# Attention scores of two layers read from q and k in two 64-row tiles

**Profiler page.** The page is one execution under the profiler, slowest core; times in us unless marked ns, Lnnn a source line. Parts: engine busy times, 40 slices in busy tenths (PEclk is TensorE's granted clock), DMA queues, the critical chain, the costliest instruction groups (busy, mean ns, idle before and its releaser), DMA issues.

```text
span 1000.7 us, 15785 instructions
## 1 busy us (share of the span) xinstructions
PE 914.8 (91%) x5704; PEld 700.9 (70%) x5704; DVE 478.4 (48%) x844; ACT 414.2 (41%) x889; POOL 69.1 (7%) x121
## 2 busy tenths in 40 slices
PE   2999999989999999889895899999989999888895
PEld 1576666767667777655684788888868888766784
DVE  0543232212277777466634824252366565456924
ACT  3421212102166656455626622242255555446623
POOL 0000000000111110021003000000010000110002
PEclk8799999989989999999898899999999999999999
DMA  9845654655410103197323122434201101488422
GB/s 340 322 166 187 233 196 142 209 212 189 126 43 22 42 21 126 57 328 258 137 84 134 38 101 74 180 108 145 64 22 43 40 23 43 149 296 268 171 85 105
DMA packets 71716, 138.35 MB, mean 138 GB/s; under 512 B 4592, under 2 KB 22256, under 8 KB 71536
## 3 DMA queue, kind: packets, MB, share of 16 engines
q1 hardware_dynamic: 68976, 127.15, 37.5%
q0 software_dynamic: 2688, 10.49, 2.7%
HBM read 121.37 MB, written 16.25 MB: 138 GB/s over the span
## 4 chain that ended last, share of the span: by engine, by line
PE 82%; DMA 5%; DVE 4%; ACT 4%; issue 3%; SPq 2%; POOL 0%; DVEq 0%; ACTq 0%
PE bank L1528 18%; PE bank L1530 18%; PE bank L1529 18%; PE bank L1831 3%; PE bank L1692 3%; PE bank L1587 3%; PE bank L1569 2%; PE bank L1743 2%; PE bank L1709 2%; PE bank L1700 2%; PE bank L1846 2%; DMA arena<-in_mod_w_a 2%; PE bank L1542 1%; PE bank L1754 1%; PE bank L1792 1%
## 5 line engine op out<-in xcount | busy, mean ns | idle before, releaser
L1528 PE MATMUL bank<-w_parts,h_parts 128*128 128x512 f32 x640 | 257.7, 403 | 7.2 <-DVE h_parts L1111 3.6
L1530 PE MATMUL bank<-w_parts,h_parts 128*128 128x512 f32 x640 | 251.7, 393 | 0.0
L1529 PE MATMUL bank<-w_parts,h_parts 128*128 128x512 f32 x640 | 251.4, 393 | 0.0
L719 ACT ACTIVATE w_parts<-arena 128x1024 fp32r<-128x1024 f32 x64 | 67.4, 1054 | 213.2 <-PE bank L1530 200.1
L1528 PEld LDWEIGHTS bank<-w_parts,h_parts 128*128 128x128 f32 x640 | 121.6, 190 | 44.5 <-issue 14.1
L1105 DVE TENSOR_TENSOR w_parts<-arena,w_parts 128x1024 fp32r<-128x1024 f32 x64 | 78.2, 1222 | 129.8 <-ACT w_parts L719 129.4
L1530 PEld LDWEIGHTS bank<-w_parts,h_parts 128*128 128x128 f32 x640 | 121.4, 190 | 26.4
L1529 PEld LDWEIGHTS bank<-w_parts,h_parts 128*128 128x128 f32 x640 | 121.7, 190 | 23.7
L1528 PE MATMUL bank<-h_parts,w_parts 128*128 128x320 f32 x256 | 90.0, 351 | 0.8 <-ACT arena L809 0.8
L1530 PE MATMUL bank<-h_parts,w_parts 128*128 128x320 f32 x256 | 79.4, 310 | 0.0
L1529 PE MATMUL bank<-h_parts,w_parts 128*128 128x320 f32 x256 | 79.3, 310 | 0.0
(11 more groups left out here) (159 smaller groups left out, 1237.6 us busy)
## 6 DMA issues: line engine op xcount, KB each, us to landing
arena<-in_w_in_a SPq DMA_DIRECT2D x32, 512.0 KB, 5.8
arena<-in_mod_w_b SPq DMA_DIRECT2D x24, 512.0 KB, 4.7
arena<-in_mod_w_a SPq DMA_DIRECT2D x4, 2048.0 KB, 15.6
arena<-in_mod_w_kv SPq DMA_DIRECT2D x16, 512.0 KB, 5.2
arena<-in_cache_a_k SPq DMA_DIRECT2D x8, 1024.0 KB, 7.0
arena<-in_cache_a_v SPq DMA_DIRECT2D x8, 1024.0 KB, 6.4
arena<-in_w_kv_b SPq DMA_DIRECT2D x16, 512.0 KB, 3.5
arena<-in_w_in_b SPq DMA_DIRECT2D x16, 512.0 KB, 3.8
```

Of the source, the lines that this page charges most:

```text
L719: nc.scalar.activation(whl[:, n % 2, 0, :], wraw[n % 2], ACT.Copy).then_inc(s_whi, 1)
L1528: mm(out, ah, wh, start=start, stop=False)
L1529: mm(out, ah, wl, start=False, stop=False)
L1530: return mm(out, al, wh, start=False, stop=stop)
```

**Timings so far.**

| What | us |
|---|---|
| median of three runs | 1003.0 (1002.16 to 1004.92) |
| span of the profiled execution | 1000.7 |
| TensorE busy in it | 914.8 |
| VectorE busy | 478.4 |
| ScalarE busy | 414.2 |
| score products of layer a, busy (L1692) | 47.7 |
| score products of layer b, busy (L1831) | 43.6 |
| GpSimd busy | 69.1 |

**Computes.**

```python
z = jnp.einsum('bqhd,bkhd->bhqk', q, k, preferred_element_type=jnp.float32) * (SB_HEAD_DIM ** -0.5)
mask = k_pos[None, :] < q_pos[:, None]
...
s = jnp.einsum('bqhcd,bkhcd->bhcqk', q, k, preferred_element_type=jnp.float32) * (DA_HEAD_DIM ** -0.5)
mask = (k_pos[None, :] // CHUNK) <= (q_pos[:, None] // CHUNK)
```

**Modification.** The scores read a head's 64 rows of q and of k directly: two products of 64 rows, one in partitions 0 to 63 and one in 64 to 127, are issued one behind the other, and both masks after them. In layer a this makes groups of two units, issued in front of every second transpose; layer b already had two per step. The copies of q and v on GpSimd, their zeros and their semaphores go. TensorE's two attention loops are written out. The samples' key buffers move into the space of `qz`: the first one of layer a and the second one of layer b are loaded earlier.

```diff
-        qz = cut(WR, 8, b=2, h=2, n=NC)
         AT = cut(KN, 0, h=2, j=NT, q=NC)
-        vst = cut(KN, 16, b=2, j=NT, n=P)
...
-        kc = [cut(RD, 8 * b, k=PK, n=D) for b in range(2)]
+        kc = [cut(WR, 8, k=PK, n=D), cut(RD, 8, k=PK, n=D)]
...
-        sbeta, sstay, sex = (cut(WR, 8 + 2.25 * b, g=2, n=KEYS) for b in range(3))
+        sbeta, sstay, sex = (cut(RD, 2.25 * b, g=2, n=KEYS) for b in range(3))
...
-        kcb = [cut(WR, 0, k=PK, n=D), cut(RD, 0, k=PK, n=D)]
+        kcb = [cut(WR, 8 * b, k=PK, n=D) for b in range(2)]
...
-            sp.wait_ge(s_stored["av"], 32)
-            sp.wait_ge(a_vst, HEAD + PAIRS)
             load_k(0, 0)
-            load_k(1, 1)
             sp.wait_ge(s_glo[0], HEAD + PAIRS)
             load(SL * YA)
             load(SL * YA + 1)
-            sp.wait_ge(a_or, HEAD + PAIRS)
+            sp.wait_ge(s_stored["av"], 32)
+            sp.wait_ge(a_av, HEAD + PAIRS)
+            load_k(1, 1)
             sp.wait_ge(s_stored["ak"], 32)
             load_v(0, 0)
             load_v(1, 1)
@@ -537,6 +534,8 @@
             for n in range(SL * B0 + 2, SL * YB):
                 load(n)
             gates(1, SL * YB)
+            sp.wait_ge(c_kt, HEAD + 4 * NSEQ)
+            sp.dma_start(kcb[1], caches["bk"][1]).then_inc(d_k[1], 16)
             sp.wait_ge(s_glo[1], HEAD + PAIRS)
...
-            def stage_q(p, b, src, done, scores, per):
-
-                pool.wait_ge(scores, p * per + (HEAD - per))
-                for h in range(2):
-                    rows = slice(HD * h, HD * (h + 1))
-                    nc.gpsimd.tensor_copy(qz[rows, b, h, :], src[rows, p, 0:SEQ]).then_inc(done, 1)
-                    pool.wait_ge(done, p * 2 + (HEAD + h + 1))
...
-            pool.wait_ge(s_mu, SL * YA)
-            for b in range(2):
-                zero(qz[HD:P, b, 0, :])
-                zero(qz[0:HD, b, 1, :])
-            wait_stage_read(pool, "q1a")
-            pool.wait_ge(s_stored["ak"], 32)
-            with pool.Fori(0, PAIRS // 2) as it:
-                for b in range(2):
-                    p = it * 2 + b
-                    stage_q(p, b, qT, a_qz, a_z, 8)
-                    pool.wait_ge(a_av, p + (HEAD - 1))
-                    nc.gpsimd.tensor_copy(vst[:, b], v[:, 0:NT, bass.ts(p, P)]).then_inc(a_vst, 1)
-                    pool.wait_ge(a_vst, p + (HEAD + 1))
...
 
             act.wait_ge(a_or, HEAD + PAIRS)
+            act.wait_ge(s_stored["av"], 32)
             read_k(ktc, c_kt, c_krA, 0, 0)
             sig_s(0)
             with act.Fori(0, NSEQ // 2 - 1) as it:
@@ -1681,16 +1650,18 @@
             pe.wait_ge(s_maskb, 1)
...
             wait_chunk_read(pe, YA - 1)
...
-            pe.wait_ge(s_zero, 4)
-
-            def scores_a(p, b, u):
-                h, q = UNITS[u]
-                w = P * (q + 1)
-                if u < 2:
-                    pe.wait_ge(a_qz, p * 2 + (HEAD + u + 1))
-                pe.wait_ge(a_sig, p * 8 + (HEAD + u - 3))
-                mm(ps[u % 4][:, 0:w], qz[:, b, h, P * q:P * (q + 1)], kT[:, p, 0:w], start=True, stop=True)
-                mm(ps[u % 4][:, P * q:w], identb, mask_sb, start=False, stop=True, skip_group_check=True).then_inc(a_z, 1)
+
+            def scores_a(p, two):
+
+                for u in (2 * two, 2 * two + 1):
+                    h, q = UNITS[u]
+                    rows, w = slice(HD * h, HD * (h + 1)), P * (q + 1)
+                    pe.wait_ge(a_sig, p * 8 + (HEAD + u - 3))
+                    mm(ps[u % 4][:, 0:w], qT[rows, p, P * q:P * (q + 1)], kT[rows, p, 0:w], start=True, stop=True)
+                for u in (2 * two, 2 * two + 1):
+                    q = UNITS[u][1]
+                    mm(ps[u % 4][:, P * q:P * (q + 1)], identb, mask_sb, start=False, stop=True, skip_group_check=True)\
+                        .then_inc(a_z, 1)
 
             def turn_a(p, u):
                 h, q = UNITS[u]
@@ -1700,38 +1671,32 @@
                     last = tp(ps[4 + u % 2][:, P * j:P * (j + 1)], beta[:, u % 4, P * j:P * (j + 1)], ident)
                 last.then_inc(a_t, 1)
 
-            def values_a(p, b):
+            def values_a(p):
                 pe.wait_ge(a_at, p * 8 + (HEAD + 8))
-                pe.wait_ge(a_vst, p + (HEAD + 1))
                 pe.wait_ge(a_or, p + HEAD)
                 for j in range(NT):
                     for h in range(2):
-                        last = mm(ps[6][HD * h:HD * (h + 1), P * j:SEQ], vst[:, b, j, HD * h:HD * (h + 1)],
+                        last = mm(ps[6][HD * h:HD * (h + 1), P * j:SEQ], v[:, j, P * p + HD * h:P * p + HD * (h + 1)],
                                   AT[:, h, j, P * j:SEQ], start=j == 0, stop=True, skip_group_check=True)
                 last.then_inc(a_av, 1)
...
             def pair_a(p, b, more):
-                for u in range(4):
-                    scores_a(p, b, u + 4)
+                for u in range(8):
+                    if u % 2 == 0 and u < 4:
+                        scores_a(p, 2 + u // 2)
+                    elif u % 2 == 0 and more:
+                        scores_a(p + 1, u // 2 - 2)
                     turn_a(p, u)
                     gate(0, p, b, u)
-                for u in range(4):
-                    if more:
-                        scores_a(p + 1, 1 - b, u)
-                    turn_a(p, u + 4)
-                    gate(0, p, b, u + 4)
-                values_a(p, b)
-
-            for u in range(4):
-                scores_a(0, 0, u)
+                values_a(p)
+
+            scores_a(0, 0)
+            scores_a(0, 1)
             for idx in range(len(HALVES[1])):
                 turn("q2a", idx)
             wait_stage_read(pe, "q2a")
-            with pe.Fori(0, PAIRS // 2 - 1) as it:
-                for b in range(2):
-                    pair_a(it * 2 + b, b, True)
-            pair_a(PAIRS - 2, 0, True)
-            pair_a(PAIRS - 1, 1, False)
+            for p in range(PAIRS):
+                pair_a(p, p % 2, p + 1 < PAIRS)
...
-            def scores_b(p, b, u):
+
+            def scores_b(p, u):
                 q = NT - 1 - u
                 w = P * (q + 1)
-                if u == 0:
-                    pe.wait_ge(b_qz, p * 2 + (HEAD + 2))
                 pe.wait_ge(b_p, p * (2 * NT) + (HEAD + 2 * u - 2))
                 for c in range(2):
-                    mm(ps[2 * (u % 2) + c][:, 0:w], qz[:, b, c, P * q:P * (q + 1)], kbT[:, p, 0:w], start=True, stop=True)
+                    rows = slice(HD * c, HD * (c + 1))
+                    mm(ps[2 * (u % 2) + c][:, 0:w], qbT[rows, p, P * q:P * (q + 1)], kbT[rows, p, 0:w], start=True, stop=True)
+                for c in range(2):
                     last = mm(ps[2 * (u % 2) + c][:, P * q:w], identb, mask_da, start=False, stop=True, skip_group_check=True)
                 last.then_inc(b_s, 1)
 
...
-            scores_b(0, 0, 0)
-            scores_b(0, 0, 1)
+            scores_b(0, 0)
+            scores_b(0, 1)
...
-            with pe.Fori(0, PAIRS // 2 - 1) as it:
-                for b in range(2):
-                    pair_b(it * 2 + b, b, True)
-            pair_b(PAIRS - 2, 0, True)
-            pair_b(PAIRS - 1, 1, False)
+            for p in range(PAIRS):
+                pair_b(p, p % 2, p + 1 < PAIRS)
```

More of the change, by code:

```diff
@@ L300, in build @@
         s_ghi, s_glo, s_g, s_gr = ([sem(f"g_{n}_{l}") for l in "ab"] for n in ("w_high", "w_low", "projected", "read"))
-        a_qz, a_vst, a_z, a_sig, a_ex, a_mul, a_t, a_at, a_av, a_or = (sem("a_" + n) for n in (
-            "q_staged", "v_staged", "z_ready", "sigmoids", "scanned", "a_ready", "t_ready", "at_ready", "o_ready", "o_read"))
+        a_z, a_sig, a_ex, a_mul, a_t, a_at, a_av, a_or = (sem("a_" + n) for n in (
+            "z_ready", "sigmoids", "scanned", "a_ready", "t_ready", "at_ready", "o_ready", "o_read"))
         c_kt, c_krA, c_krV, c_q, c_z, c_sig, c_ex, c_mul, c_t, c_at, c_av, c_or, c_ot, c_od = (sem("c_" + n) for n in (
@@ L308, in build @@
         c_k, c_v, c_vn = ([sem(f"c_{n}_in{b}") for b in range(2)] for n in ("k", "v", "vnew"))
-        b_qz, b_s, b_mx, b_nb, b_p, b_rc, b_c1, b_w, b_t, b_wt, b_o, b_or = (sem("b_" + n) for n in (
-            "q_staged", "s_ready", "max", "neg_max", "p_ready", "reciprocal", "coefficient", "w_ready", "t_ready",
+        b_s, b_mx, b_nb, b_p, b_rc, b_c1, b_w, b_t, b_wt, b_o, b_or = (sem("b_" + n) for n in (
+            "s_ready", "max", "neg_max", "p_ready", "reciprocal", "coefficient", "w_ready", "t_ready",
             "wt_ready", "o_ready", "o_read"))
@@ L562, in load_vb @@
                 sp.dma_start(vnewb[b][0:NEW], bv_rows[s].rearrange("q (c n) -> q c n", c=2)).then_inc(d_vn[b], 16)
-            load_kb(1, 1)
             load_vb(0, 0)
@@ L601, in _ @@
         def _(pool):
-            for s in (a_qz, a_vst, c_q, b_qz, d_q):
+            for s in (c_q, d_q):
                 pool.sem_inc(s, HEAD)
@@ L663, in _ @@
             residual(0)
-            pool.wait_ge(c_t, HEAD + 2 * NSEQ)
-            for b in range(2):
```

(24 more changed lines are left out.)

**Estimate beforehand.** The prediction took TensorE to bound both attention stages. A gain of 17 us from overlapping tiles, less 13 for leaving the 64-row form, plus 3 from earlier loads, made 7 us: 996 us, range 981 to 1005.

**After the run.** The edit saved 1.6% of the run time.

The changed kernel takes 985.68 us (984.74 to 988.76, four runs) against 1002.58 us of the kernel before on the same chip: ratio 0.9839, 95% interval 0.9817 to 0.986, or 16.9 us less. The profiled execution spans 983.6 us against 1000.7. TensorE's busy time falls from 914.8 to 897.2 us, 17.6 less; GpSimd's falls from 69.1 to 38.3.

What follows compares the result with a forecast made beforehand.

Steps and rivals of the forecast that it cites:

- TensorE sets the time in both attentions: Both attention stages: TensorE is the limit, busy 24.68 and 25.00 of 25 us, so what the change takes from it counts.
- the GpSimd copies and loop branches were hidden: Both attention stages: the removed GpSimd copies (3.54 and 2.44 us) and the loop branches were hidden behind TensorE.
- The two row tiles overlap by a quarter of their products' time, 17 us: Score products, 68 us in both layers: a group of two takes three passes' time and not four, saving 17 us.
- The quarter: Score products: share saved, read from 0.43 us value steps as one tile's second pass beside the next's first; 17 us.
- Leaving the 64-row form: Change from a 64-row score product to a 128-row one: 0.20 us lost in each of 64 groups, 13 us back.
- Entering it: Start of each 64-row group: strongest opposing case, some 0.2 us 64 times, 13 us more, time ending near 1009 us.
- The earlier loads of the samples' keys: Where the samples begin: loading the sample keys earlier may give some 3 us.
- The predicted sum: Whole kernel: 17 us from overlap, less 13 for leaving the 64-row form, plus 3 from earlier loads, 7 us gained.
- its main step: Score products of both layers: overlap of the two row tiles saves a quarter, 17 us.

**Why the prediction was right in direction and short in size.**

The cause of the gain is that two 64-row products run wholly side by side. With the products put back to 128 rows (their scores are then sums over both heads) and everything else of the change kept, the kernel took 1000.98 us, the time of the kernel before (1001.28 us on that chip, ratio 0.9998, 0.9979 to 1.0016); with two row tiles it takes 985.68 us against 1002.58 (ratio 0.9839).

The sum by the runs: the score products cost 68 us in both layers with 128 rows (0.85 us for one of 512 columns). Side by side they cost half, 34 us less: a group of two 512-wide products held TensorE for 1.06 us, and for 1.72 us with 128 rows. Each of the 64 groups pays 0.09 us to enter the 64-row form and 0.21 us to leave it, 64 x 0.30 = 19 us. The net is 15 us; undoing it cost 15.8.

Point by point:

- TensorE sets the time in both attentions, and the GpSimd copies and loop branches were hidden: right. The kernel with the copies gone and the loops written out, but 128-row products, gained 0.3 us, by its interval nothing.
- **The two row tiles overlap by a quarter of their products' time, 17 us: this step failed; they overlap wholly, 34 us.** The quarter was read from the values products of the kernel before, on two 64-column tiles, where two weight loads come per 0.43 us step. The prediction took these for a second pass of one tile beside a first pass of the other. The block of a pair's values products as a whole says otherwise. TensorE's and the weight loads' timelines of the kernel before:

```profile
318.20 2.38 PE L1709 MATMUL bank<-arena 128*64 128x512 f32 x16 [0.25 <-ACT arena L827]
320.51 0.70 PE L1692 MATMUL bank<-arena 128*128 x2
```

```profile
318.20 0.20 PEld L1709 LDWEIGHTS bank<-arena 128*64 128x64 f32 x4 [0.51 <-ACT arena L827]
```

The eight values products have widths of 512, 384, 256 and 128, two each, the same columns as a pair's scores: 4.25 us one after the other, 2.13 wholly side by side. The block takes 320.51 - 318.20 = 2.31 us, which is 2.13 and 0.18 for leaving the form; with a quarter's overlap it would take three quarters of 4.25, 3.19 us. The four loads at its start fit this: the first passes of both tiles, and the second passes behind them. So the start of the block stood one line above the loads that the reading rested on: the end and the start of a whole block are to be compared with its serial time before a step inside it is interpreted. The experiment on just this point, both products in the same 64 rows, made a 512-wide group 1.91 us long instead of 1.06, and the kernel 27.9 us longer.

- Leaving the 64-row form costs 0.20 us, 13 us in all: right, 0.21 measured.
- Entering it was put at nothing in the sum and named as the risk, at 0.2 us a time and 1009 us in the end: it is real, but 0.09 us a time, 6 us in all. The Trainium skill, TensorEngine Tiling (Array Packing), section Key Properties, says that a change of tiling mode, not just of tile, drains TensorE. The traces agree in that each change costs time, 0.09 us in and 0.21 out. With each mask between the two products of a group the switches doubled, the overlap went, and the kernel took 1033.36 us. The grouping in twos, with both masks behind, is what makes the tiles pay.
- The earlier loads of the samples' keys, 3 us: mostly wrong. Waits of TensorE at the start of the samples of layer a are the same in both traces (0.8 us with no releaser shown, and 0.8 and 0.7 us on ScalarE). Only in layer b does one shrink. From the views of TensorE's waits around that start, before and then after (us in total, times, longest):

```profile
PE bank L1743 <- DMA arena<-in_cache_b_k: 1.5, 1, 1.5
```

```profile
PE bank L1708 <- DMA arena<-in_cache_b_k: 0.4, 1, 0.4
```

That is 1.1 us, of which 0.3 comes back as a wait on VectorE in the same views (0.3 and then 0.6 us). In layer a the changed kernel even waits 0.8 us, at 423.16 us, for the keys of a later sample, which the kernel before does not. So the loads are worth about nothing.

The predicted sum, 17 - 13 + 3 = 7 us, should have been 34 - 13 - 6 + 0 = 15; 16.9 us were measured, between 14.0 and 18.3 by the interval of the ratio. The two smaller errors, the entry at nothing and the loads at 3 us, together 9 us too favourable, hid part of the 17 us that the overlap was short: by luck the forecast is nearer than its main step.

**What to carry to other kernels.**

Where a contraction has 64 rows, two float32 products, one in partitions 0 to 63 and one in 64 to 127, issued back to back into different banks, took the time of one (1.06 us for 512 columns, leaving included, where one alone took the same); padding the other half with zeros wastes it. Count the switches: here each group paid 0.30 us, so that a group of two 512-wide float32 products saved 0.57 us (1.72 - 1.06 - 0.09) and one of two 128-wide products lost 0.08 (0.44 - 0.43 - 0.09). Keep products of the other form out of the group: even a short mask between the two made this kernel 48.2 us longer. And gather narrow products into larger groups if buffers allow (this was not tried).

**What was not expected.**

Layer a gained 10.8 us and layer b 6.3 from the same groups. One part of it is what comes ahead of a group. In layer a the 256-wide groups of all pairs but the first stand behind the values, which are themselves on two column tiles. The timelines of the kernel with 128-row products and of the changed kernel:

```profile
339.04 1.13 PE L1660 MATMUL bank<-arena 128*128 128x256 f32 x4
340.01 0.28 PE L1663 MATMUL bank<-maskb 128*128 128x128 bf16 x2
```

```profile
332.36 0.70 PE L1660 MATMUL bank<-arena 64*128 64x256 f32 x4
332.99 0.28 PE L1663 MATMUL bank<-maskb 128*128 128x128 bf16 x2
```

The 128-row products pay for a change of form there too: they take 0.97 us, and 0.87 in layer b, where they stand behind 128-row products. So in these groups the entry cost nothing more than before, and the group gained 0.34 us, while in layer b its gain of 0.15 us (0.87 - 0.63 - 0.09) goes again in the wait for ScalarE behind the masks (0.40 us until the gate's first product, 0.26 with 128-row products).

Another part arose before the first values product of layer a: from the first score product to there it took 26.1 us in the kernel before, 26.8 with 128-row products and 22.9 after. The granted clock has a part in it. Windows of 4 us of the kernel before, the changed kernel and the one with 128-row products, in this order (busy us and records of PE, PEld, DVE, ACT, POOL; then clock, DMA share, GB/s):

```profile
286.00:290.00 4.00, 4.00 (x20) 3.63 (x19) 1.98 (x4) 2.35 (x5) 0.00 (x0) 0.57 0.01 2
```

```profile
274.00:278.00 4.00, 3.26 (x11) 1.61 (x11) 1.42 (x4) 1.99 (x2) 0.00 (x0) 0.50 0.01 4
...
286.00:290.00 4.00, 4.00 (x34) 3.68 (x35) 3.12 (x5) 3.27 (x8) 0.00 (x0) 1.00 0.00 2
```

```profile
286.00:290.00 4.00, 3.31 (x15) 2.53 (x14) 3.08 (x5) 0.60 (x1) 0.00 (x0) 0.59 0.00 0
```

Where the attention of layer a begins TensorE has gaps, and the granted clock falls in all three kernels: in the changed one to 0.50, the 1.2 GHz level, from 274 to 278 us. In these two profiles with 128-row products it falls a second time, after TensorE was busy for only 2.21 and 1.87 of the 4 us ahead (282 to 286 us). In that of the changed kernel it does not, though TensorE was busy for 2.03 us there. The kernel before with its loops written out, with 128-row products too, shows no second fall either (1.00 from 282 to 290 us), so 128-row products do not always bring it; one profile of each kernel does not tell how often it occurs. That kernel took 24.0 us to the first values product and 142.4 for all of layer a, so that some 2 of the 10.8 us go with the clock. From the first values product to the end of layer a's attention the profiles agree: 118.6 us before, 118.4 with the loops written out, 118.3 with 128-row products, and 111.0 after.
